# A hybrid SSD and RG-LRU layer on eight cores: residual tiles loaded on eight semaphores, and the final norm's squares on ScalarE

**Profiler page.** The page is one execution under the profiler, slowest core; times in us unless marked ns, Lnnn a source line. Parts: engine busy times, 40 slices in busy tenths (PEclk is TensorE's granted clock), DMA queues, the critical chain, the costliest instruction groups (busy, mean ns, idle before and its releaser), DMA issues.

```text
span 1188.6 us, 18949 instructions; the slowest of 8 cores (1183.3 to 1188.6 us)
## 1 busy us (share of the span) xinstructions
PE 1095.4 (92%) x6237; PEld 535.8 (45%) x6354; DVE 591.6 (50%) x812; ACT 480.4 (40%) x867; POOL 273.3 (23%) x265
## 2 busy tenths in 40 slices
PE   2899989999899899898979999999999999999996
PEld 1455455544455444343435554444444444444442
DVE  4654177721488727776845563333333333335566
ACT  5426646664466549888613362111111111112221
POOL 6900068810478532332310000000000000000000
PEclk9899989999899989999989999999999999999999
DMA  9642200000411271110196009104400280001112
GB/s 217 157 65 30 36 2 2 1 1 5 52 20 20 37 181 32 18 18 24 65 201 145 2 19 138 22 1 58 76 1 1 32 129 1 1 1 54 71 72 88
DMA packets 41660, 62.22 MB, mean 52 GB/s; under 512 B 5456, under 2 KB 31056, under 8 KB 41568
## 3 DMA queue, kind: packets, MB, share of 16 engines
q0 software_dynamic: 29920, 28.87, 17.9%
q1 hardware_dynamic: 11648, 32.14, 8.5%
HBM read 81.49 MB, written 8.39 MB: 76 GB/s over the span
## 4 chain that ended last, share of the span: by engine, by line
PE 84%; DVE 5%; issue 5%; DMA 3%; ACT 2%; DVEq 0%; POOL 0%; SPq 0%; ACTq 0%; POOLq 0%
PE P L1091 13%; PE P L1097 13%; PE P L1113 12%; PE P L1004 5%; PE P L788 4%; PE P L700 4%; PE P L974 4%; PE P L772 4%; PE P L807 4%; PE P L693 3%; PE P L996 3%; PE P L943 3%; PE P L952 2%; DMA arena<-w_in 2%; PE P L957 2%
## 5 line engine op out<-in xcount | busy, mean ns | idle before, releaser
L1718 ACT ACTIVATE arena<-P 128x512 f32<-128x512 f32 x88 | 52.3, 597 | 338.8 <-PE P L1091 338.8
L1449 DVE TENSOR_TENSOR arena<-arena,P 128x512 bf16<-128x512 f32 x88 | 60.5, 688 | 232.1 <-PE P L1097 225.9
L1113 PE MATMUL P<-arena 128*128 128x512 bf16 x690 | 157.2, 378 | 10.8 <-DVE arena L1457 9.4
L1091 PE MATMUL P<-arena 128*128 128x512 bf16 x691 | 165.3, 379 | 1.2 <-DVE arena L1417 0.5
L1097 PE MATMUL P<-arena 128*128 128x512 bf16 x688 | 164.8, 379 | 0.8
L1457 DVE TENSOR_TENSOR arena<-arena,P 128x512 f32<-128x512 f32 x128 | 86.9, 686 | 52.5 <-PE P L1113 52.4
L1113 PEld LDWEIGHTS P<-arena 128*128 128x128 bf16 x704 | 64.5, 97 | 101.1 <-issue 35.9
L1097 PEld LDWEIGHTS P<-arena 128*128 128x128 bf16 x704 | 68.9, 98 | 83.1
L1091 PEld LDWEIGHTS P<-arena 128*128 128x128 bf16 x704 | 68.7, 98 | 83.0 <-issue 0.6
L660 POOL DMA_DIRECT2D arena<-w_gate x4 | 3.7, 914 | 338.0 <-PE P L1113 222.3
L641 POOL TENSOR_TENSOR arena<-arena 128x1024 bf16<-128x1024 f32 x16 | 44.4, 2773 | 113.0 <-DVE arena L1341 113.0
(11 more groups left out here) (196 smaller groups left out, 1731.2 us busy)
## 6 DMA issues: line engine op xcount, KB each, us to landing
arena<-x SPq DMA_DIRECT2D x32, 512.0 KB, 7.5
out<-arena SPq DMA_DIRECT2D x16, 512.0 KB, 2.6
arena<-w_in POOLq DMA_DIRECT2D x12, 512.0 KB, 8.2
arena<-w_out SPq DMA_DIRECT2D x8, 512.0 KB, 6.6
arena<-w_in POOLq DMA_DIRECT2D x3, 1024.0 KB, 11.8
arena<-w_gate POOLq DMA_DIRECT2D x2, 1536.0 KB, 15.7
arena<-w_up POOLq DMA_DIRECT2D x2, 1536.0 KB, 24.8
arena<-w_down POOLq DMA_DIRECT2D x2, 1536.0 KB, 32.4
```

What stands on the lines that cost most here:

```text
L1091: mm = pe.matmul(P[bg][:, :], lhsT=wgs[sl][:, kc, f * 128:(f + 1) * 128], rhs=u2T[:, kc, tg * 512:(tg + 1) * 512], start=kc == 0, stop=kc ...
L1113: mm = pe.matmul(P[4 + dh][:, :], lhsT=hb[:, f, j * 128:(j + 1) * 128], rhs=wds[sl][:, f, dh * 512:(dh + 1) * 512], start=f == 0, stop=f = ...
L1449: dve.tensor_tensor(out=hb[:, f, :], in0=sgb[step % 2], in1=P[2 + step % 2][:, :], op=ALU.mult).then_inc(s_hf, 1)
L1718: act.activation(out=sgb[step % 2], in_=P[step % 2][:, :], func=AF.Silu).then_inc(s_sg, 1)
```

**Old kernel.**

| what | value |
|---|---|
| time, median of 3 runs | 1190.65 us (1188.71 to 1192.77) |
| profiled execution, its own time | 1190.32 us |
| its span, slowest core (cores 1183.3 to 1188.6) | 1188.6 us |
| TensorE matmul busy | 1095.4 us (92%) |
| VectorE busy | 591.6 us (50%) |
| ScalarE busy | 480.4 us (40%) |
| chain that ended last | TensorE 84%, VectorE 5%, issue 5%, DMA 3%, ScalarE 2% |
| loads of x: 32 of 512 KB, issue to landing | 7.5 us, median |
| squares of the second norm on ScalarE, one tile (L1475) | 1.06 us |

**Computes.**

```python
y_ssd = ssd_mixer(z, xbc, dt_raw, ...)            # [8, 2064, 1024]
y_lru = rglru_mixer(g_lru, x_lru, ...)            # [8, 2064, 1024]
h = h + jnp.concatenate([y_ssd, y_lru], axis=-1) @ w_out[li]    # w_out [2048, 1024]
u = rmsnorm(h, norm2_w[li])
h = h + (jax.nn.silu(u @ w_gate[li]) * (u @ w_up[li])) @ w_down[li]   # 1024 -> 2816 -> 1024
h = rmsnorm(h, final_norm_w)
return h[:, N_META:]                              # [8, 2048, 1024] f32
```

**Modification.** SyncE's loads of x use eight semaphores, and tile i waits for an SSD add of tile i - 8. The second norm's weights are issued after tile 12, where they stood after tile 4. GpSimd issues the first group of feed-forward weights after the tenth SSD add, where it was the sixth. The squares of the final norm are done by ScalarE, ahead of its logarithm and exponential, where VectorE did them.

```diff
-        s_xh = [sem("xres_in%d" % i) for i in range(4)]
+        s_xh = [sem("xres_in%d" % i) for i in range(8)]
...
                 elif i == 12:
                     sp.wait_ge(s_yl, 16)
                     sp.wait_ge(s_gmm, 32)
-                if i >= 4:
-                    sp.wait_ge(s_hs, 2 * (i - 4) + 1)
-                sp.dma_start(out=h1[:, i, :], in_=x[i * 128:(i + 1) * 128, :]).then_inc(s_xh[i % 4], 16)
-                if i == 4:
-                    sp.wait_ge(s_yl, 16)
+                if i >= 8:
+                    sp.wait_ge(s_hs, 2 * (i - 8) + 1)
+                sp.dma_start(out=h1[:, i, :], in_=x[i * 128:(i + 1) * 128, :]).then_inc(s_xh[i % 8], 16)
+                if i == 12:
                     sp.dma_start(out=nw2_bc, in_=norm2_w[0:1, :].partition_broadcast(128)).then_inc(s_nw2, 16)
...
                     pool.wait_ge(s_yl, 16)
-                    pool.wait_ge(s_hs, 6)
+                    pool.wait_ge(s_hs, 10)
...
-                dve.wait_ge(s_xh[i % 4], 16 * (i // 4 + 1))
+                dve.wait_ge(s_xh[i % 8], 16 * (i // 8 + 1))
...
-                        if q == NG - 1:
-                            dve.wait_ge(s_hadd, ((q * 4 + tg) * 4 + j) * 2 + 2)
-                            if ti >= 1:
-                                dve.wait_ge(s_ssf, ti)
-                            dve.scalar_tensor_tensor(out=junk_n2, in0=h1[:, ti, :], scalar=1.0, in1=h1[:, ti, :], op0=ALU.mult, op1=ALU.mult,
-                                                     accum_out=stat[:, 0, ti:ti + 1]).then_inc(s_ssf, 1)
-
-                            if ti >= 1:
-                                final_scale(ti - 1)
+                        if q == NG - 1 and ti >= 1:
+                            final_scale(ti - 1)
...
-                            rstd(128, tg * 4 + j, tg * 4 + j, s_ssf, s_lnf, s_rsf)
+                            ti = tg * 4 + j
+                            act.wait_ge(s_hadd, (q * 16 + ti) * 2 + 2)
+                            sumsq(128, h1[:, ti, :], junk_n2, ti, ti, s_ssf)
+                            rstd(128, ti, ti, s_ssf, s_lnf, s_rsf)
```

**Outcome.** Run time went down by 1.3%.

| what | before | after |
|---|---|---|
| time, median of 4 runs each | 1189.78 us (1188.71 to 1192.77) | 1174.77 us (1172.77 to 1178.85) |
| ratio of the times, 95% interval | | 0.9872 (0.9846 to 0.9897) |
| profiled execution, its own time | 1190.32 us | 1178.85 us |
| its span, slowest core | 1188.6 us (core 4) | 1177.2 us (core 7) |

The kernel is 1.28% faster, between 1.0% and 1.5%. Runs in which one die showed a lower clock are left out of every time and ratio here, which leaves three runs of the experiment with the squares alone and two of the one with the semaphores alone.

A forecast was written before the change was run, and what follows sets the result against it. TensorE was taken to bound the kernel (92% busy), so closing its gaps counts: 5 + 7 + 1 = 13 us off 1190.65, so 1177.5 us. Range 1173 to 1183 us, faster 0.92, same 0.05, slower 0.03.

The forecast's parts named there:

- 5 us at the out-projection: Before the gram matmuls: seven adds run through, grams at 597.3, 5.8 us sooner; 5 us net counted.
- 7 us in the last feed-forward group: Without the squares VectorE needs about 2.5 us a tile, just under TensorE's 2.75; a gain of 7 us.
- 1 us at the end: After the last matmul: with the squares beside the previous scale, the final scale ends about 1 us sooner.
- The price of the norm weights: Out-projection: norm weights queue behind tiles 9 to 12 and beside feed-forward weights; the first apply, some 12 us later, may wait.
- The other cores' gaps: The other cores are up to 5 us shorter, perhaps with smaller gaps.
- 0.7 was allowed for: Last feed-forward group: the first scale of each four tiles still waits for ScalarE's square and table load; 0.7 us left.
- 2.6 us as the wait of every four tiles: Last feed-forward group: wait taken for each four tiles, of which 0.7 us stays, for a gain of 7 us.
- a small extra: Out-projection: the shorter gap may keep TensorE's clock up; no size given.

The follow-up runs named there:

- the experiment with the squares alone: Kernel before with only the final norm's squares moved from VectorE to ScalarE; loads of x and weights as before: 1182.17 us, ratio 0.9939.
- the one with the semaphores alone: Kernel before with eight semaphores and feed-forward weights from the tenth add, norm weights left after tile 4, final norm as before: 1190.81 and 1187.50 us.

**Why the prediction was right, and which step of it missed.**

The forecast was 1177.5 us, 13 us off, as a sum of 5 us at the out-projection, 7 us in the last feed-forward group and 1 us at the end. Measured were 15.0 us between the medians (1189.78 to 1174.77 us), and by stage, in medians over the cores, 6.4 + 0.6, 6.2 and 1.2 us. The first term was 2.0 us too small and the second 0.8 us too large; that these errors cancel in part is luck.

The main cause is that the change closes two separate gaps of TensorE, of about equal price. With the part for the residual tiles alone (the loads of x, the second norm's weights and the first feed-forward weights) the kernel took 0.9935 of the time before, with the squares on ScalarE alone 0.9939; the product, 0.9874, is within the intervals the 0.9872 of the whole change.

**The gap at the out-projection: place and mechanism right, the part of the change that closes it wrongly named.** It was said that VectorE's adds run through once residual tile 5 has landed early, and that the gram matmuls (the sums of squares of the RG-LRU output, which wait for those adds) then start about 8.1 us after the start of the last scan (589.24 to 597.3). They do: 8.0 or 8.1 us on every core, where it was 14.5 in the median. It was also right that tile 5's load stood behind the second norm's weights. But the prediction put the gain down to the eight semaphores ("With eight semaphores tiles 4 to 7 are issued before that"). It counted the move of the norm weights only as a cost. With the semaphores, the waits for older tiles and the later feed-forward weights, but the second norm's weights left behind tile 4, the grams still came 14.3 us after the last scan, and the time was 1187.5 and 1190.8 us. With nothing but the norm weights moved from behind tile 4 to behind tile 7, on four semaphores, that fell to 8.1 us and the time to 1180.86 us, from 1189.08, ratio 0.9933. So the cause is the place of one load in SyncE's program: the norm weights wait for the whole gated product, and every load behind them stood behind that wait. As the change moves that load too, the forecast held although it credited another edit; in this step that is luck. The trace of the kernel before shows SyncE's order, with tile 5 as the first load of the second line:

```profile
595.22 0.33 SPq L488 DMA_DIRECT2D arena<-norm_w  x1
...
596.13 15.27 SPq L485 DMA_DIRECT2D arena<-x  x6
```

The Trainium skill, "DMA: Bandwidth & Descriptors", section "Anatomy of one DMA — SWDGE (gpsimd) path", says that a wait on a semaphore is done by the sequencer that issues the DMA, before the DMA is dispatched. The trace agrees for these loads of SyncE: tile 5 was issued at 596.13 us, behind the norm weights at 595.22 and 6.9 us after the last scan's start, while with only the norm weights moved it was issued at 577.32 us, 9.3 us ahead of that run's last scan.

**The price of the norm weights, and the other cores.** In the forecast 0.8 us net were taken off for a possible wait on the norm weights, which would land later. They did land later (13.5 us after issue in place of 5.4), but cost nothing: their first use, the apply, came 18.8 us after their issue, where the forecast had it due some 12 us later, and so 5.3 us after they landed. The other cores' gaps were guessed smaller than those of the core that was read; they were mostly larger (from the last scan to the grams 14.5 us in the median against 13.9), so that the stage gave 6.4 us where this core gave 5.8.

**The last group: right, 0.8 us too much.** Before, VectorE spent 3.8 us on a tile (two adds, the squares, a scale) against 2.75 us of down matmuls, and the matmuls waited 9.2 us for its adds. Two tiles of the kernel before, near its end:

```profile
1172.82 1.28 DVE L1457 TENSOR_TENSOR arena<-arena,P 128x512 f32<-128x512 f32 x2
...
1173.65 2.75 PE L1113 MATMUL P<-arena 128*128 128x512 bf16 x12 [1.55 <-DVE arena L1457]
1174.27 1.22 DVE L1462 SCALAR_TENSOR_TENSOR arena<-arena 128x1024 bf16<-128x1024 f32 x1 [0.17 <-DVE arena L1457]
...
1175.42 1.28 DVE L1434 SCALAR_TENSOR_TENSOR arena<-arena,stat 128x1024 f32<-128x1024 f32 x1
...
1176.62 1.28 DVE L1457 TENSOR_TENSOR arena<-arena,P 128x512 f32<-128x512 f32 x2
```

The adds start 3.80 us apart, and 1.15 of these lie between the start of the squares (L1462) and that of the scale (L1434). Without the squares the matmuls wait 2.7 us. The wait that stayed was foreseen in its place and size: the first scale of each four tiles waits 0.68 us for ScalarE's square, table load, logarithm and exponential, and one matmul row starts 0.61 us late, where 0.7 was allowed for. The load of ScalarE's function table takes 1.28 us in this trace; the Trainium skill, "ScalarE: Activation LUTs", section "What ACT_TABLE_LOAD costs", gives 1283 ns for the load itself, and the trace agrees. The drain of some 1380 ns that the section adds for every switch does not show here: 1.36 us lie between the end of the read before the load (1156.97) and the start of the logarithm behind it (1158.33).

6.2 us came of the 7 forecast. The forecast took 2.6 us as the wait of every four tiles and left 0.7 of it; that would be 7.6 us in four sets. But 2.6 is the wait of the last set: the first waited only 1.4 us, all four 9.2, and 9.2 less four times 0.7 is 6.4.

**The end: right.** From the end of the last matmul to the end of the last scale it took 5.31 us and takes 4.07 on the core read, as the squares no longer stand on VectorE between the last adds and the last two scales.

**The clock: a small extra, and it came.** It was thought possible that the shorter gap keeps TensorE's clock up. The clock fell all the same (last section), but the sixteen gram matmuls and the eight behind them took 4.5 us where they took 5.0, in medians over the cores, and from the first gram to the first feed-forward matmul 0.6 us were gained. In the medians of the three kernels that have the long gap these matmuls took 4.7 to 5.0 us, in those of the three with the short one 4.3 to 4.5; by core the two groups overlap.

What the later feed-forward weights and the eight semaphores each bring by themselves was not measured; in the stages no gain of the two together shows.

**What to carry to other kernels.**

A load that must wait long belongs behind every load in the same issuing queue that is needed sooner: read the order of issue before adding buffers or semaphores, as here one moved load gave as much (ratio 0.9933) as the whole part with eight semaphores (0.9935). Where two engines alternate on a tile, add up what each spends on one; the squares were 1.15 us of VectorE's 3.8 against 2.75 on TensorE, and ScalarE, which stood idle for 3.30 us ahead of each of the last two logarithms, had room for them. Gains in stages that are both limited by waits of TensorE could be added here, as nothing off the path, such as a weight's landing, turned into the new wait.

**What the runs showed of the hardware.**

TensorE's clock fell even after the short gap. Each line below is a window of core 4 after the change: its length, the busy time and count of TensorE's matmuls, its weight loads, VectorE, ScalarE and GpSimd, then the granted clock, the DMA share and GB/s:

```profile
588.00:591.00 3.00, 3.00 (x15) 1.20 (x13) 3.00 (x4) 0.00 (x0) 1.30 (x1) 1.00 0.85 322
591.00:593.80 2.80, 0.11 (x1) 0.00 (x0) 2.80 (x6) 0.00 (x0) 0.70 (x2) 1.00 0.85 195
593.80:595.00 1.20, 1.14 (x17) 1.17 (x18) 0.51 (x1) 0.00 (x0) 1.20 (x2) 0.79 0.74 242
595.00:598.20 3.20, 3.20 (x11) 1.18 (x10) 0.60 (x4) 1.98 (x5) 1.47 (x2) 0.55 0.99 305
```

And core 4 before, over the same work:

```profile
594.50:603.00 8.50, 0.06 (x1) 0.00 (x0) 2.82 (x6) 0.00 (x0) 3.31 (x4) 0.72 0.75 156
603.00:605.00 2.00, 1.86 (x16) 1.84 (x18) 0.53 (x1) 0.00 (x0) 0.00 (x0) 0.50 1.00 208
605.00:608.40 3.40, 3.23 (x8) 1.18 (x8) 0.60 (x4) 1.98 (x5) 0.00 (x0) 0.50 1.08 233
```

On this core the clock is still full after an idle stretch of 2.8 us; it falls while the sixteen gram matmuls run (0.79, 1.33 us for all of them against 1.86 before), and the next eight matmuls run near the lower of TensorE's two levels, 1.2 GHz (0.55, 3.34 us). This differs by core: on cores 0, 2 and 6 the clock had fallen before the first gram, all sixteen ran at 0.50 in 1.86 or 1.87 us, as before the change, and it was full again sooner. So two thirds of the idle time were removed, and most of the slow matmuls behind it stayed.
